# A forgetting-attention stage reordered into a pipeline over pairs of heads

## The chip, the core and the metric

The kernel runs on one core of one Trainium2 chip. The metric is the device time of one execution in microseconds. A core has TensorE (PE, matmuls; its weight loads are shown apart as PEld), VectorE (DVE), ScalarE (ACT), GpSimd (POOL) and SyncE (SP, which issues the weight loads here). Every engine works through its own program in order; semaphores order the engines among each other.

## The reference

The program computes a block of two layers (feed-forward, mixer, feed-forward) and then a second block of two layers. The mixer of the first block's second layer is the one that matters here, forgetting attention with 16 heads of 64, 512 tokens and 1024 features:

```python
proj = h @ w_in                                   # w_in (D, 3D+H)
q, k, v, f_logit = jnp.split(proj, [d_, 2 * d_, 3 * d_], axis=-1)
q = rms_norm(q.reshape(b_, s_, FOX_HEADS, FOX_HEAD_DIM), q_gain) * (FOX_HEAD_DIM ** -0.5)
k = rms_norm(k.reshape(b_, s_, FOX_HEADS, FOX_HEAD_DIM), k_gain)
cum_f = jnp.cumsum(jax.nn.log_sigmoid((f_logit + b_f).astype(jnp.float32)), axis=1)
# per head, causal: s = q k^T + cum_f[q] - cum_f[k]; p = softmax(s); o = p v
return o @ w_o
```

## The kernel before, in words

Activations lie transposed: a chunk is 128 features (one pair of heads) by 512 tokens. To keep float32 accuracy a matrix product is made of three matmuls per 128 x 128 tile of weights, high times high, high times low, low times high; `products` (line 1603) issues them, 24 for a *unit*, which is one 128-column slice of weights over all eight chunks of h. SyncE loads the slices into four slots (`load`, 436). ScalarE copies a slice to the high part `w_hi` (`convert`, 629), VectorE subtracts to get `w_lo` (`convert`, 1015). There are two buffers of each, so the weights of unit u + 2 are converted when unit u is done. The order of work is the order in which each engine's program is written; there is no planner.

The Fox stage (`fox`, at 530, 816, 1514 and 1964) has four steps, one after the other, each for all 16 heads:

- Projections: 24 units for q, k and v in a loop of six steps (1965 to 1972) and one of 16 columns for the forget gate. The first two units run together, paced by the chunks of h as the norm makes them (`first_pair`, 1617). ScalarE copies each bank to `work` (822).
- v is transposed into token rows (1975 to 1982; copied by 835); VectorE and ScalarE make the cumulative gate (1523 to 1532, 828 to 832).
- `small_norms` (1710, 710, 1175): VectorE squares a chunk (1166), TensorE sums it over the 64 features of a head (1718), ScalarE takes Ln (723) and Exp (729) of the sums, VectorE scales (1188), then ScalarE makes the high part (708) and VectorE the low part (1172). It goes by groups of four chunks: four Ln, then four Exp. The high parts are written over h.
- `attention` (1724, 740, 1199): for each head four blocks of 128 queries. TensorE makes the scores of a block, four matmuls over 64 or 48 rows and one for the mask (1738 to 1747), into one of four banks; VectorE takes the maximum (1212); ScalarE the exp with its row sums (753). VectorE divides by the sums (1219, 1226). TensorE transposes the weights (1762), ScalarE and VectorE copy them (764, 1241), and TensorE multiplies them with v (1770). TensorE issues the scores of head h + 1 ahead of the outputs of head h. After an odd head the pair's output is split into a high part (773) and a low part (1247), which lie over h.

Then `output_product` (1791) multiplies with w_o once the last pair's parts are ready, and the residual is added.

Of the kernel before, what the change touches and what calls it, by code (L numbers as in the profile page):

```python
# [89 lines left out]
def build(nc, A, out):  # L90
    ctx = ExitStack()
    with ctx:
# [198 lines left out]
        def rk(i):  # L291
# [110 lines left out]
        def fox_attention():  # L402
            heads = []
            for h in range(16):
                r = slice((h % 2) * 64, (h % 2) * 64 + 64)
                c = h // 2
                v = [wk(16 + c)[:, t * P + (h % 2) * 64:t * P + (h % 2) * 64 + 64] for t in range(TB)]
                maps = [((chunk(h_hi, c)[r], rk(c)[r]), (chunk(h_lo, c)[r], rk(8 + c)[r]))]
                heads.append(dict(maps=maps, v=v, bias=h))
            return dict(heads=heads, causal=True, p=lambda h, a: wk(FOX_P + 4 * (h % 2), 4),  # L410
                        pt=lambda kc: wk(FOX_T + kc), split=lambda c: (chunk(h_hi, c), chunk(h_lo, c)), plain=None)
# [21 lines left out]
        def _(sp):  # L433
# [96 lines left out]
            def fox():  # L530
                w = A["fox_w_in"][0]

                def step(j):
                    for c in range(4):
                        load(columns(w, j * (4 * P) + c * P), c, j)
                looped(sp, 6, step)
                n.unit += 24
                loads([columns(w, 3 * D, 16)])
                loads([columns(A["fox_w_o"][0], d * P) for d in range(DC)])
# [86 lines left out]
        def _(act):  # L626
# [189 lines left out]
            def fox():  # L816
                def step(j):
                    for c in range(4):
                        convert(c + 2, j)
                        z = n.z + c  # L820
                        act.wait_ge(unit_done, 4 * j + n.unit + c + 1)
                        nc.scalar.activation(chunk(work, 4 * j + c), bank[z % 4][:], ACT.Copy).then_inc(z_ready, 1)
                looped(act, 6, step)
                n.unit += 24
                n.z += 24
                project([(wk(FOX_F), 16)])
# [12 lines left out]
                attention(fox_attention())  # L839
# [166 lines left out]
        def _(dve):  # L1006
# [507 lines left out]
            def fox(s):  # L1514
                def step(j):
                    for c in range(4):
                        convert(c + 2, j)
                looped(dve, 6, step)
                n.unit += 24
                n.z += 24  # L1520
                converts(1)
                n.z += 1
# [13 lines left out]
                for cum in fox_cum_low:  # L1536
                    split_low(*cum)
# [62 lines left out]
        def _(pe):  # L1600
# [363 lines left out]
            def fox():  # L1964
# [181 lines left out]
```

## Time and profile before

| what | us |
|---|---|
| median of three runs | 4431.83 |
| lowest and highest run | 4430.81, 4432.5 |
| span of the profiled execution, first to last instruction | 4428.0 |
| TensorE busy in it | 3972.1 (90%) |
| VectorE busy | 1926.5 (44%) |
| ScalarE busy | 1401.3 (32%) |
| GpSimd busy | 145.5 (3%) |
| mean granted clock of TensorE, as a share of the full one | 0.915 |

The profile gives no time of its own for the profiled execution beyond its span; what lies around a span is what a run's time has above it. The page puts 78% of the chain that ended last on TensorE, 9% on VectorE and 6% on ScalarE. A busy share of TensorE counts the time in which a matmul is in flight, at whichever clock was granted, so it has to be read beside the granted clock: 1.00 is 2.4 GHz and 0.50 is 1.2 GHz.

### The profile page before, as it was taken

To read this page: it belongs to the slowest core of one execution; us is meant where nothing else is said; L and a number is where in the kernel's file an instruction comes from. 1 tells how busy PE (TensorE), PEld (TensorE's weight loads), DVE (VectorE), ACT (ScalarE), POOL (GpSimd) and SP (SyncE) were. 2 spreads that over 40 slices of the span, in tenths; PEclk is the share of its full clock that TensorE was granted. 3 is DMA by queue.
4 is the path that set the end of the run, shared out by engine and by line. 5 is a ranking of instruction groups with operands and counts; after the bars stand their busy time and mean duration, and the time that the engine had idled before them with its cause. 6 is when DMAs were issued, how large, how long until landed. Compare 5 with 4: busy or idle time off the path is not lost.

```text
span 4428.0 us, 45107 instructions
## 1 busy us (share of the span) xinstructions
PE 3972.1 (90%) x16532; PEld 3063.7 (69%) x16532; DVE 1926.5 (44%) x2693; ACT 1401.3 (32%) x2072; POOL 145.5 (3%) x106
## 2 busy tenths in 40 slices
PE   6999599999999789999777789999987786998999
PEld 5887488878877347887344668778862465787887
DVE  6632775333332533333345554443335447444332
ACT  3222322232233533323333332332233333323221
POOL 1000200000000000000000000000001000000000
PEclk8999799999999689999887779999997885999999
DMA  7733376333333002333110113323330110232332
GB/s 258 240 113 88 106 254 208 93 89 95 94 89 89 0 1 79 97 95 113 29 34 5 43 38 96 91 86 96 95 97 5 34 44 5 76 99 78 99 93 88
DMA packets 626887, 390.79 MB, mean 88 GB/s; under 512 B 17088, under 2 KB 584256, under 8 KB 625600
## 3 DMA queue, kind: packets, MB, share of 16 engines
q1 hardware_dynamic: 621376, 376.82, 29.0%
q10 hardware_dynamic: 5376, 12.14, 0.8%
q8 instruction: 88, 1.44, 0.1%
q14 instruction: 47, 0.39, 0.0%
HBM read 386.81 MB, written 2.10 MB: 88 GB/s over the span
## 4 chain that ended last, share of the span: by engine, by line
PE 78%; DVE 9%; ACT 6%; issue 3%; DMA 2%; POOL 1%; SPq 0%; ACTq 0%; DVEq 0%; POOLq 0%
PE bank L1611 21%; PE bank L1613 21%; PE bank L1612 21%; PE bank L1770 3%; DMA work<-in_ada_w 1%; PE bank L1738 1%; ACT w_hi L638 1%; PE bank L1762 1%; PE bank L1718 1%; PE bank L1626 1%; DVE ada_acc L1039 1%; PE bank L1627 1%; PE bank L1628 1%; PE bank L1857 1%; PE bank L1637 1%
## 5 line engine op out<-in xcount | busy, mean ns | idle before, releaser
L1022 DVE TENSOR_TENSOR w_lo<-stage,w_hi 128x1024 fp32r<-128x1024 f32 x587 | 720.3, 1227 | 1825.5 <-ACT w_hi L638 1825.4
L1611 PE MATMUL bank<-h_hi,w_hi 128*128 128x512 f32 x3128 | 1229.2, 393 | 46.7 <-DVE h_lo L1274 32.3
L1613 PE MATMUL bank<-h_hi,w_lo 128*128 128x512 f32 x3128 | 1223.2, 391 | 0.0
L1612 PE MATMUL bank<-h_lo,w_hi 128*128 128x512 f32 x3128 | 1222.4, 391 | 0.0
L638 ACT ACTIVATE w_hi<-stage 128x1024 fp32r<-128x1024 f32 x587 | 622.0, 1060 | 1852.2 <-PE bank L1613 1761.8
L1611 PEld LDWEIGHTS bank<-h_hi,w_hi 128*128 128x128 f32 x3128 | 591.1, 189 | 178.0 <-DVE h_lo L1274 34.6
L1612 PEld LDWEIGHTS bank<-h_lo,w_hi 128*128 128x128 f32 x3128 | 591.3, 189 | 123.2 <-issue 1.4
L1613 PEld LDWEIGHTS bank<-h_hi,w_lo 128*128 128x128 f32 x3128 | 590.3, 189 | 124.3
L1613 PE MATMUL bank<-a_hi,w_lo 128*128 128x512 f32 x1056 | 410.8, 389 | 0.0
L1611 PE MATMUL bank<-a_hi,w_hi 128*128 128x512 f32 x1056 | 410.8, 389 | 0.0
L1612 PE MATMUL bank<-a_lo,w_hi 128*128 128x512 f32 x1056 | 410.8, 389 | 0.0
L1613 PEld LDWEIGHTS bank<-a_hi,w_lo 128*128 128x128 f32 x1056 | 198.2, 188 | 41.4
L1612 PEld LDWEIGHTS bank<-a_lo,w_hi 128*128 128x128 f32 x1056 | 198.2, 188 | 41.0
L1611 PEld LDWEIGHTS bank<-a_hi,w_hi 128*128 128x128 f32 x1056 | 198.2, 188 | 41.0
L1857 PE MATMUL bank<-work 64*128 64x128 f32 (+1 forms) x640 | 132.4, 457 | 75.8 <-DVE work L1397 43.1
L1857 PEld LDWEIGHTS bank<-work 64*128 64x128 f32 x640 | 117.5, 325 | 91.8 <-issue 45.1
L678 ACT ACTIVATE a_hi<-prod 128x512 f32 (+1 forms) x132 | 83.5, 632 | 265.0 <-DVE prod L1110 265.0
L753 ACT ACTIVATE work<-bank,nmax 128x512 f32<-128x512 f32 (+3 forms) x160 | 98.8, 622 | 163.1 <-DVE nmax L1212 163.0
L1117 DVE TENSOR_TENSOR a_lo<-prod,a_hi 128x512 f32 (+1 forms) x132 | 91.2, 691 | 105.6 <-ACT a_hi L678 105.6
L1762 PEld LDWEIGHTS bank<-consts,work 128*128 128x128 f32 x416 | 59.8, 177 | 95.6 <-issue 77.1
L1212 DVE TENSOR_REDUCE nmax<-bank 128x1 f32<-128x512 f32 (+3 forms) x160 | 93.0, 607 | 58.5 <-PE bank L1740 32.5
L1626 PE MATMUL bank<-h_hi,w_hi 128*128 128x512 f32 x144 | 64.5, 448 | 53.4 <-DVE h_lo L1070 53.4
(243 smaller groups left out, 3664.6 us busy)
## 6 DMA issues: line engine op xcount, KB each, us to landing
stage<-in_ffn_w_in SPq DMA_DIRECT2D x176, 512.0 KB, 3.9
stage<-in_w_in SPq DMA_DIRECT2D x108, 512.0 KB, 3.9
stage<-in_w_gate_up SPq DMA_DIRECT2D x88, 512.0 KB, 3.8
ada_stage<-in_ada_w SPq DMA_DIRECT2D x128, 256.0 KB, 4.4
work<-in_ada_w SPq DMA_DIRECT2D x128, 256.0 KB, 6.0
stage<-in_ffn_w_out SPq DMA_DIRECT2D x64, 512.0 KB, 4.1
stage<-in_w_down SPq DMA_DIRECT2D x32, 512.0 KB, 3.9
stage<-in_ffn_w_out SPq DMA_DIRECT2D x32, 384.0 KB, 3.4
```

The source lines that it names most:

```text
L638: nc.scalar.activation(w_hi[:, w * WORDS:(w + 1) * WORDS], stage[:, slot * WORDS:(slot + 1) * WORDS], ACT.Copy).then_inc(w_hi_ready, 1)
L753: nc.scalar.activation(at_["p"](h, a)[:, b * S:b * S + width], bank[b][:, 0:width], ACT.Exp, bias=nmax[:, col:col + 1], accum_out=rsum[:, ...
L1022: nc.vector.tensor_tensor(w_lo[:, w * WORDS:(w + 1) * WORDS], stage[:, slot * WORDS:(slot + 1) * WORDS], w_hi[:, w * WORDS:(w + 1) * WORDS ...
L1117: nc.vector.tensor_tensor(chunk(a_lo, 2 * j + c // 2), chunk(prod, p % 2), chunk(a_hi, 2 * j + c // 2).bitcast(F32), ALU.subtract).then_in ...
L1212: nc.vector.tensor_reduce(nmax[:, col:col + 1], bank[b][:, 0:width(b)], AX.X, ALU.max, negate=True).then_inc(nmax_ready, 1)
L1611: nc.tensor.matmul(dst, wh, chunk(hi, k), start=first and a == 0, stop=False)
L1612: nc.tensor.matmul(dst, wh, chunk(lo, k), start=False, stop=False)
L1613: ins = nc.tensor.matmul(dst, wl, chunk(hi, k), start=False, stop=last and a == len(ks) - 1)
L1626: nc.tensor.matmul(dst, wh, chunk(h_hi, k), start=k == 0, stop=False)
L1762: ins = nc.tensor.transpose(bank[4 + t % 2][:, b * P:(b + 1) * P], at_["p"](h, 0)[:, b * S + kc * P:b * S + (kc + 1) * P], ident)
L1770: ins = nc.tensor.matmul(ob[rows:rows + 64, lo:S], heads[h]["v"][kc], at_["pt"](kc)[:, lo:S], start=kc == 0, stop=kc == TB - 1)
L1857: ins = nc.tensor.matmul(dst, key, qt[r, qs[0]:qs[0] + qs[1]], start=True, stop=True)
```

## The change

The stage's four steps become one pipeline over the eight pairs of heads. The units are issued in the order f, q0, k0, v0, q1, and then k, v of pair c + 1 and q of pair c + 2 for each pair c. Each kind has two chunks of buffers. Between the units stand, for pair c, the scores and outputs of its two heads and the statistics, roots, norms, high and low parts of the next pair's chunks, one chunk at a time. Scores go through three banks instead of four, statistics and transposes of v share one bank, and after the first five all units share one. The outputs go to places of their own (`o_hi`, `o_lo`), so that h stays whole, and the output product waits for each pair's parts by itself. The loops over units are written out. The core of the diff follows; the bodies left out (exps, maxima, normalise, copies, scores, outputs) are those of `attention` for one head. In them, ScalarE's `copies` of an odd head ends with the high part of the pair's output, and VectorE's with its low part.

```diff
@@ -297,11 +297,28 @@
         POOL_Y = bank[4:6] + bank[0:4] + bank[6:8]
-        FOX_F, FOX_CUM, FOX_P, FOX_T = 24, 25, 28, 36
-        fox_norms = [dict(srcs=[wk(c)], ones=blk64, rows=P, scale=1.0 / 64,
-                          outs=[(wk(c), wk(c), sgain[:, 0:1] if c < 8 else vec[:, VEC["fox_k"]:VEC["fox_k"] + 1])],
-                          split=(wk(c), chunk(h_hi, c) if c < 8 else chunk(h_lo, c - 8), rk(c)))
-                     for c in range(16)]
+        FOX_Q, FOX_QH, FOX_K, FOX_KH, FOX_V, FOX_P, FOX_T, FOX_F, FOX_CUM = 0, 2, 4, 6, 8, 10, 18, 22, 23
+        fox_order = [("f", 0), ("q", 0), ("k", 0), ("v", 0), ("q", 1)]
+        for pair_ in range(DC - 1):
+            fox_order += [("k", pair_ + 1), ("v", pair_ + 1)] + ([("q", pair_ + 2)] if pair_ + 2 < DC else [])
+        fox_unit = {what: rel for rel, what in enumerate(fox_order)}
+        FOX_AT = {"q": FOX_Q, "k": FOX_K, "v": FOX_V}
+        def fox_bank(rel):
+            return bank[6 + (rel % 2 if rel < 5 else 0)]
...
+        def fox_head(h):
...
+                first_col = {"q": 0, "k": D, "v": 2 * D}
+                loads([columns(w, 3 * D, 16) if kind == "f" else columns(w, first_col[kind] + c * P)
+                       for kind, c in fox_order])
...
+                def evict(kind, c):
+                    rel = fox_unit[kind, c]
+                    convert(rel + 2)
+                    act.wait_ge(unit_done, n.unit + rel + 1)
+                    if kind == "f":
+                        nc.scalar.activation(wk(FOX_F)[0:16], fox_bank(rel)[0:16, :], ACT.Copy).then_inc(z_ready, 1)
+                        return
+                    if kind == "q" and c >= 2:
+                        act.wait_ge(score_ready, TB * (2 * c - 2))
+                    if kind == "k" and c >= 2:
+                        act.wait_ge(score_ready, TB * (2 * c - 2))
+                    if kind == "v" and c >= 2:
+                        act.wait_ge(head_done, 2 * c - 2)
+                    nc.scalar.activation(fox_raw(kind, c), fox_bank(rel)[:], ACT.Copy).then_inc(z_ready, 1)
+                def inverse_root(kind, c):
+                    item = 2 * c + (kind == "k")
+                    act.wait_ge(gsum_done, item + 1)
+                    if item >= 4:
+                        act.wait_ge(gnormed, item - 3)
+                    r = rbuf(item, P)
+                    nc.scalar.activation(r, bank[3][:], ACT.Ln, scale=1.0 / 64, bias=eps[:, 0:1]).then_inc(gln_ready, 1)
+                    act.wait_ge(gln_ready, item + 1)
+                    nc.scalar.activation(r, r, ACT.Exp, scale=-0.5).then_inc(grstd_ready, 1)
+                def high(kind, c):
+                    act.wait_ge(gnormed, 2 * c + (kind == "k") + 1)
+                    if c >= 2:
+                        act.wait_ge(score_ready, TB * (2 * c - 2))
+                    nc.scalar.activation(fox_high(kind, c), fox_raw(kind, c), ACT.Copy).then_inc(qk_hi_ready, 1)
+                def turned_v(c):
+                    act.wait_ge(v_turned, c + 1)
+                    nc.scalar.activation(fox_raw("v", c), bank[3][:], ACT.Copy).then_inc(v_ready, 1)
...
+                evict("f", 0)
+                evict("q", 0)
                 act.wait_ge(gate_steps, 1)
-                nc.scalar.activation(sg[0:16, 0:S], sg[0:16, 0:S], ACT.Exp).then_inc(gate_steps, 1)
+                nc.scalar.activation(prod[0:16, 0:S], prod[0:16, 0:S], ACT.Exp).then_inc(gate_steps, 1)
                 act.wait_ge(gate_steps, 2)
-                nc.scalar.activation(sg[0:16, 0:S], sg[0:16, 0:S], ACT.Ln, bias=ones[0:16, 0:1]) \
+                nc.scalar.activation(prod[0:16, 0:S], prod[0:16, 0:S], ACT.Ln, bias=ones[0:16, 0:1]) \
                     .then_inc(gate_steps, 1)
-                for c in range(DC):
-                    act.wait_ge(v_turned, c + 1)
-                    nc.scalar.activation(wk(16 + c), bank[4 + c % 2][:], ACT.Copy).then_inc(v_ready, 1)
-                small_norms(fox_norms)
+                evict("k", 0)
+                inverse_root("q", 0)
+                evict("v", 0)
+                inverse_root("k", 0)
+                turned_v(0)
+                high("q", 0)
                 for cum in fox_cum_high:
                     split_high(cum_ready, 1, *cum)
-                attention(fox_attention())
+                high("k", 0)
+                evict("q", 1)
+                exps(0)
+                inverse_root("q", 1)
+                for c in range(DC):
+                    exps(2 * c + 1)
+                    if c + 1 < DC:
+                        evict("k", c + 1)
+                    copies(2 * c)
+                    if c + 1 < DC:
+                        high("q", c + 1)
+                        inverse_root("k", c + 1)
+                        evict("v", c + 1)
+                        turned_v(c + 1)
+                        high("k", c + 1)
+                        exps(2 * c + 2)
+                    if c + 2 < DC:
+                        evict("q", c + 2)
+                    copies(2 * c + 1)
+                    if c + 2 < DC:
+                        inverse_root("q", c + 2)
...
+                for c in range(DC):
+                    normalise(2 * c)
+                    maxima(2 * c + 1)
+                    if c + 1 < DC:
+                        low_weights("k", c + 1)
+                        squared("k", c + 1)
+                    copies(2 * c)
+                    if c + 1 < DC:
+                        low_of("q", c + 1)
+                        normed("k", c + 1)
+                        low_weights("v", c + 1)
+                        low_of("k", c + 1)
+                    normalise(2 * c + 1)
+                    if c + 1 < DC:
+                        maxima(2 * c + 2)
+                    if c + 2 < DC:
+                        low_weights("q", c + 2)
+                        squared("q", c + 2)
+                    copies(2 * c + 1)
+                    if c + 2 < DC:
+                        normed("q", c + 2)
...
+                def unit(kind, c):
+                    rel = fox_unit[kind, c]
+                    pe.wait_ge(z_ready, rel - 1 if rel < 5 else rel)
+                    products(fox_bank(rel)[:], rel, range(DC), h_hi, h_lo, True, True)
+                def stat(kind, c):
+                    item = 2 * c + (kind == "k")
+                    pe.wait_ge(gsq_ready, item + 1)
+                    if item:
+                        pe.wait_ge(gln_ready, item)
+                    if kind == "q" and c:
+                        pe.wait_ge(v_ready, c)
+                    nc.tensor.matmul(bank[3][:], blk64, chunk(sq, item % 2), start=True, stop=True) \
+                        .then_inc(gsum_done, 1)
+                def turn_v(c):
+                    pe.wait_ge(z_ready, fox_unit["v", c] + 1)
+                    pe.wait_ge(gln_ready, 2 * c + 2)
+                    for t in range(TB):
+                        ins = nc.tensor.transpose(bank[3][:, t * P:(t + 1) * P], fox_raw("v", c)[:, t * P:(t + 1) * P],
+                                                  ident)
+                    ins.then_inc(v_turned, 1)
+                def scores(h):
+                    if h % 2 == 0:
+                        pe.wait_ge(qk_ready, 4 + h)
...
+                        if e >= 3:
+                            pe.wait_ge(exp_ready, e - 2)
...
+                first_pair([bank[6][:], bank[7][:]], (16, P))
+                unit("k", 0)
+                stat("q", 0)
+                unit("v", 0)
+                stat("k", 0)
+                turn_v(0)
+                unit("q", 1)
+                scores(0)
+                stat("q", 1)
                 for c in range(DC):
-                    pe.wait_ge(z_ready, n.z - 9 + c + 1)
-                    if c >= 2:
-                        pe.wait_ge(v_ready, c - 1)
-                    for t in range(TB):
-                        ins = nc.tensor.transpose(bank[4 + c % 2][:, t * P:(t + 1) * P],
-                                                  wk(16 + c)[:, t * P:(t + 1) * P], ident)
-                    ins.then_inc(v_turned, 1)
-                pe.wait_ge(v_ready, DC)
-                small_norms(fox_norms)
-                n.qk += 18
-                pe.wait_ge(qk_ready, n.qk)
-                attention(fox_attention())
-                pe.wait_ge(o_ready, n.opair)
-                output_product(h_hi, h_lo)
+                    scores(2 * c + 1)
+                    if c + 1 < DC:
+                        unit("k", c + 1)
+                    outputs(2 * c)
+                    if c + 1 < DC:
+                        stat("k", c + 1)
+                        unit("v", c + 1)
+                        turn_v(c + 1)
+                        scores(2 * c + 2)
+                    if c + 2 < DC:
+                        unit("q", c + 2)
+                    outputs(2 * c + 1)
+                    if c + 2 < DC:
+                        stat("q", c + 2)
...
+                output_product(o_hi, o_lo, o_ready, 0)
```

## Rows read from the trace of the kernel before

**Rows 1.** Busy time by stretch: stretch, length, each engine's busy time, granted clock, DMA.
```profile
1286.80:1426.90 140.10, 138.27 (x600) 113.98 (x601) 38.59 (x37) 41.30 (x54) 0.00 (x0) 0.99 0.31 87
1426.90:1481.50 54.60, 25.13 (x65) 11.16 (x64) 38.05 (x60) 45.88 (x70) 0.00 (x0) 0.72 0.04 11
1481.50:1660.10 178.60, 161.29 (x608) 85.53 (x608) 69.85 (x185) 56.87 (x168) 0.00 (x0) 0.78 0.00 1
```
**Rows 2.** Timeline of TensorE: start, length, engine, line, operation, tiles, [idle before, releaser].
```profile
1481.50 0.47 PE L1738 MATMUL bank<-h_lo,h_hi 64*128 64x128 f32 x1 [15.62 <-DVE work_r L1172]
```
**Rows 3.** Timeline of ScalarE and VectorE in the projections, 1405 to 1418.
```profile
1410.71 1.06 ACT L638 ACTIVATE w_hi<-stage 128x1024 fp32r<-128x1024 f32 x1 [3.90 <-PE bank L1613]
1411.68 0.58 ACT L822 ACTIVATE work<-bank 128x512 f32 x1
...
1416.15 1.06 ACT L638 ACTIVATE w_hi<-stage 128x1024 fp32r<-128x1024 f32 x1 [3.90 <-PE bank L1613]
...
1411.81 1.23 DVE L1022 TENSOR_TENSOR w_lo<-stage,w_hi 128x1024 fp32r<-128x1024 f32 x1 [4.21 <-ACT w_hi L638]
```
**Rows 4.** Groups by line, ScalarE, 1426.9 to 1481.5: busy us, mean ns | idle before.
```profile
L723 ACT ACTIVATE sg<-bank,eps 128x512 f32<-128x512 f32 x8 | 5.2, 685 | 1.4 <-PE bank L1718 1.4
...
L729 ACT ACT_TABLE_LOAD x4 | 5.1, 1283 | 0.1
L729 ACT ACTIVATE sg<-sg 128x512 f32<-128x512 f32 x8 | 4.6, 621 | 0.0
```
**Rows 5.** Groups by line, VectorE, 1426.9 to 1481.5.
```profile
L1172 DVE TENSOR_TENSOR work_r<-work,h_hi 128x512 fp32r<-128x512 f32 x8 | 5.0, 684 | 0.0
...
L1188 DVE SCALAR_TENSOR_TENSOR work<-work,sgain,sg 128x512 f32<-128x512 f32 x4 | 2.8, 749 | 0.1
```
**Rows 6.** Timeline of TensorE, one head at the granted clock 1.00, 1623 to 1634.
```profile
1623.03 0.32 PE L1738 MATMUL bank<-h_lo,h_hi 64*128 64x128 f32 x1
...
1625.67 0.50 PE L1738 MATMUL bank<-h_lo,h_hi 64*128 64x512 f32 x1
...
1626.86 0.94 PE L1762 MATMUL bank<-consts,work 128*128 128x128 f32 x7
1629.11 1.07 PE L1770 MATMUL bank<-work 128*64 128x512 f32 x2 [1.31 <-ACT work L764]
...
1632.35 0.33 PE L1738 MATMUL bank<-h_lo,h_hi 64*128 64x128 f32 x1
```
**Rows 7.** Timeline of VectorE and ScalarE in the same stretch.
```profile
1624.37 0.17 DVE L1219 RECIPROCAL rinv<-rsum 128x4 f32<-128x4 f32 x1
...
1625.77 1.08 DVE L1212 TENSOR_REDUCE nmax<-bank 128x1 f32<-128x128 f32 x3
...
1626.45 0.20 ACT L753 ACTIVATION_READ_ACCUMULATOR work<-bank,nmax 128x1 f32 x1
```
**Rows 8.** Chain that ended last, 1426 to 1484: start, length, what.
```profile
1440.00 3.91 PE bank L1718 x8
```
**Rows 9.** The page's DMA issues: size each, median us from issue to landing.
```profile
stage<-in_ffn_w_in SPq DMA_DIRECT2D x176, 512.0 KB, 3.9
```
**Rows 10.** Busy time by stretch of 4 us, columns as in rows 1.
```profile
1286.00:1290.00 4.00, 3.16 (x8) 2.52 (x9) 3.89 (x6) 2.01 (x3) 0.00 (x0) 0.50 0.00 0
1290.00:1294.00 4.00, 4.00 (x18) 3.29 (x17) 3.90 (x7) 2.13 (x3) 0.00 (x0) 0.91 0.02 4
...
1298.00:1302.00 4.00, 2.21 (x10) 1.51 (x10) 1.50 (x2) 2.79 (x4) 0.00 (x0) 1.00 0.00 0
1302.00:1306.00 4.00, 4.00 (x19) 3.30 (x18) 0.95 (x1) 0.19 (x1) 0.00 (x0) 1.00 0.76 204
...
1430.00:1434.00 4.00, 0.00 (x0) 0.00 (x0) 1.24 (x3) 2.87 (x4) 0.00 (x0) 0.58 0.45 131
1434.00:1438.00 4.00, 3.53 (x16) 2.88 (x16) 3.60 (x7) 2.54 (x6) 0.00 (x0) 0.56 0.00 0
```
**Rows 11.** Timeline of TensorE at the granted clock 0.50, 1486 to 1490.
```profile
1488.15 0.47 PE L1738 MATMUL bank<-h_lo,h_hi 64*128 64x128 f32 x1
```

More of the change, by code:

```diff
@@ L840, in fox @@
+                n.unit += len(fox_order)
+                n.z += len(fox_order)
+                n.item += 2 * DC
+                n.square += 2 * DC
+                n.block += TB * 2 * DC
+                n.turn += TB * 2 * DC
+                n.head += 2 * DC
+                n.opair += DC
                 output_product()
@@ new lines, in low_of, with maxima @@
+                def low_of(kind, c):
+                    low(fox_raw(kind, c), fox_high(kind, c), fox_low(kind, c))
+                def maxima(h):
+                    for b in range(TB):
+                        e = h * TB + b
+                        col = (h % 2) * 8 + b
+                        dve.wait_ge(score_ready, e + 1)
+                        nc.vector.tensor_reduce(nmax[:, col:col + 1], bank[e % 3][:, 0:(b + 1) * P], AX.X, ALU.max,
+                                                negate=True).then_inc(nmax_ready, 1)
@@ L1538, in fox @@
+                n.unit += len(fox_order)
+                n.z += len(fox_order)
+                n.item += 2 * DC
+                n.square += 2 * DC
+                n.block += TB * 2 * DC
+                n.turn += TB * 2 * DC
+                n.head += 2 * DC
+                n.opair += DC
                 coefficients(s)
-                attention(fox_attention())
                 output_product()
@@ L1961, in mix @@
                 n.merge += 32
[L1962 removed]
+                output_product(m_hi, m_lo, m_ready, DC * l)
             def fox():
[L1965 to L1971 removed]
@@ new lines, in outputs, with turn, weigh @@
+                def outputs(h):
+                    pe.wait_ge(p_scaled, (h + 1) * TB)
+                    head = fox_head(h)
+                    rows = (h % 2) * 64
+                    c = h // 2
+                    def turn(kc):
+                        t = 4 * h + kc
+                        if t >= 2:
+                            pe.wait_ge(pt_ready[t % 2], t // 2)
+                        for b in range(kc, TB):
+                            ins = nc.tensor.transpose(bank[4 + t % 2][:, b * P:(b + 1) * P],
+                                                      head["p"][:, b * S + kc * P:b * S + (kc + 1) * P], ident)
+                        ins.then_inc(turned, 1)
+                    def weigh(kc):
+                        t = 4 * h + kc
+                        pe.wait_ge(pt_ready[t % 2], t // 2 + 1)
+                        ins = nc.tensor.matmul(bank[7][rows:rows + 64, kc * P:S], head["v"][kc],
+                                               fox_pt(kc)[:, kc * P:S], start=kc == 0, stop=kc == TB - 1)
+                        if kc == TB - 1:
+                            ins.then_inc(head_done, 1)
+                    if h % 2 == 0:
+                        pe.wait_ge(v_ready, c + 1)
+                        if c:
+                            pe.wait_ge(o_ready, c)
+                    turn(0)
+                    for kc in range(1, TB):
+                        turn(kc)
+                        weigh(kc - 1)
+                    weigh(TB - 1)
@@ L1991, in _ @@
+                n.unit += len(fox_order)
+                n.z += len(fox_order)
+                n.item += 2 * DC
+                n.square += 2 * DC
+                n.block += TB * 2 * DC
+                n.turn += TB * 2 * DC
+                n.head += 2 * DC
+                n.opair += DC
+                n.qk += 2 * DC + 2
+                output_product(o_hi, o_lo, o_ready, 0)
             pe.wait_ge(consts_loaded, 48)
```

178 lines of the change are left out of this document (118 added, 60 removed).

## The prediction

> **What bounds the kernel now.** I read the page, then the busy time by stretch, then the timeline and the groups of the Fox stage. The page's chain lies on TensorE for most of the span, so only what TensorE does or waits for in the Fox stage can pay. The stage has three stretches that the change touches [rows 1]. In the projections TensorE is full at a granted clock of 0.99. In the 54.6 us of v transposes, gate and norms it is busy for 25.1 us; the first score matmul finds TensorE idle for 15.6 us behind VectorE's last low part [rows 2]. The 178.6 us of attention look full, but at a clock of 0.78. Per pair of heads that makes 24 projection units x 5.44 / 8 = 16.3, 54.6 / 8 = 6.8 and 178.6 / 8 = 22.3, together **45.4 us**. The output product is not changed.
>
> **Durations.** A unit of 24 matmuls takes 5.44 us (1416.15 - 1410.71); converting the weights after it and copying its bank takes ScalarE 1.55 us, the low weights VectorE 1.23 us more [rows 3]. One root costs ScalarE Ln 0.69 + Exp 0.62 + two table loads of 1.28 [rows 4]; norm and low part cost VectorE 0.75 and 0.68, the square I take at 0.7 like the latter [rows 5]. A head at the full clock: three score blocks 2.64 us, the fourth 1.15, two transposed rows 0.93, 1.3 us idle until ScalarE's copy, then 3.2 us to the next head; 9.3 in all, 8.0 without the wait [rows 6]. Normalising takes 1.40 us before the first maximum can start, and from there the first exp is out 0.88 us later [rows 7]. A sum of squares is 3.91 / 8 = 0.49 us [rows 8]. ScalarE's other 512-column copies I take at 0.6, as the bank's copy [rows 3].
>
> **The change, one pair in the steady state, at the full clock.** TensorE's order is: statistics of q, scores(odd), unit k, outputs(even), statistics of k, unit v, v transposes, scores(even), unit q, outputs(odd). Count from the end of the previous odd head's outputs.
>
> A, scores(odd). TensorE does the statistics and three blocks until 3.25. The fourth reuses a bank of three, so it waits for the first block's exp. That exp stands behind the whole root of q, because both engines are in order: ScalarE copies the output pair (0.6), loads the Ln table (1.28), Ln (0.69), loads Exp (1.28), Exp (0.62); VectorE then norms q (0.75), normalises the even head (1.40), takes the maximum, exp (0.88). With some 0.2 of handovers that is 7.7, so TensorE idles **4.45 us**; the fourth block ends at 8.85. Unit k until 14.3.
>
> B, outputs(even). Two transposes end at 15.2, but ScalarE must first convert weights and empty k's bank (1.55) before its copy (0.6): idle **1.3**. VectorE's low weights, square and copy (1.23 + 0.7 + 0.6) come out just as the second product needs them. Outputs and statistics of k end at 20.25, unit v at 25.7.
>
> C, scores(even). The transposes of v wait for v's bank (1.55 and a handover): idle **1.65**; 0.6 of transposes; then ScalarE's copy of v (0.6), k's high part (0.6) and VectorE's low part (0.7), all ahead of the scores: idle **2.05**. Scores 3.8, until 33.75; unit q until 39.2.
>
> D, outputs(odd): as B, idle **1.3**, until 44.7.
>
> So a period is **44.7 us** against 45.4: 34.0 us of work and 10.75 of new waits. The 54.6 us without units become waits inside the pairs. Roots of single chunks replace groups of four: before, Exp was loaded four times for 16 roots [rows 4] and Ln about as often; afterwards each root loads both, and those of q stand in A.
>
> Ends. The first pair of units ends at 1299.8, as before. From there to the fourth block of scores(1): w_lo 1.8, units k and v 10.9, statistics 1.0, waiting for k's root 3.2, v transposes 0.6, unit q 5.4, scores(0) 4.0 with 1.2 for its first exp, scores(1) 3.8 with 5.75 (root of q and the fourth exp of head 0): 37.7 plus 0.4 of handovers, so 1337.9. Six periods: 268.2. Then k, outputs, v and C of the last pair 24.9, and three heads' outputs and the last scores without units 21.5: output product at 1652.5 instead of 1660.1, **-7.6 us**, if TensorE keeps the full clock throughout.
>
> The eviction loop written out, the 33 weight loads in new order (one takes 3.9 us [rows 9] and is issued two units or more ahead), the other places of o_hi and o_lo, and the output product starting on finished chunks I cost at nothing: the units between cover the loads, and without that cover a unit would wait 3.9.
>
> **The clock.** After 1.8 us idle between full units (2.21 busy of 4) the clock stayed at 1.00; in the longer idle, of which 1430 to 1434 is a part, it fell to half (1.2 of 2.4 GHz): 0.58 over four microseconds is 3.4 us at half [rows 10]. It came back 3.9 us after TensorE restarted at 1286.8 (3.16 busy of 4, then 0.91 over the next four), and 3.1 us after 1434.4. Scores at half take 6.65 us instead of 3.8 (1481.50 to 1488.15) [rows 2, 11]. The waits I price from below at nothing (1.8 us held the clock; a gain is excluded, since the sum is already at the full clock) and from above at half clock in all four segments. A is nearest to the falling row: half speed for 3.1 to 3.9 us costs half of it, 1.8. C has 3.7 idle in 4.3, its parts near the holding row, its whole near the falling one; I take the fall, somewhat into the scores: 2.4 of the 2.85, and 1.8 in unit q: 4.2. B and D, with 1.3, hold. That is 6.0 a pair, 36.0 over six; two such waits ahead of the pairs 3.6; at the end C 4.2, and three heads at the old mean of 11.2 instead of 9.3 cost 5.7 less what their waits hide, 3.8. Together 47.6. **Sum: -7.6 + 47.6 = +40.0 us.**
>
> The Trainium skill speaks against such a layout: by "TensorE: Matmul & The Clock Gate", section "HAM oscillation — how this bites in real kernels", a loop that waits between bursts pays the clock's return at every burst. The rows at 1286 to 1294 and 1434 agree for long waits, the row at 1298 does not for a short one; by that rule for every wait the sum would be that of rival 2, by the holding row for every wait that of rival 1.
>
> The loads are 1.28 us, and Ln starts at once after them [rows 4]. In "ScalarE: Activation LUTs", section "What ACT_TABLE_LOAD costs", each switch takes about 2.66 us with a drain; by that A would wait 2.8 us longer and eight pairs cost 22 us more. No drain shows here, and the trace decides.
>
> The profile's span is 4428.0 us; the runs lie 3.8 above it at the median, for what is around the span, so I add +40.0 to 4431.83: **4471.8 us**.
>
> **Rivals.** (1) Not slower: the clock holds. Full units stand on both sides of every wait, and 1.8 us held; against it, A is longer than what it held for, and scores alone did not bring the clock back. It decides if less than 7.6 us is lost in all, about 1 us a pair: -7.6, **4424**. (2) The clock falls in all four segments: A 2.8 with a slow fourth block, C 4.65, B and D 1.6 each for the outputs and 1.8 in the unit behind B: 12.5 a pair, 75, and 19 at the ends, -7.6: **4518**. For it: heads before had only 1.3 us of wait and 0.78. (3) Ln and Exp load nothing between them: A gives back 2.6 a pair, 21 us: **4451**. The loads in rows 4 speak against it. The Trainium skill would have it so: in "ScalarE: Activation LUTs", section "Table sets: the hidden batching unit", one set holds both; the trace of before disagrees. (4) It does not overlap, as the engines' orders chain a pair's steps: only if the walk above is wrong by several microseconds a pair; it widens the range.
>
> **How the numbers follow.** Forecast 0.64, clock holds 0.20, falls everywhere 0.12, no loads 0.04. A measurement here tells 0.2%, 8.9 us. Holding alone is -0.17%, on the edge between same and faster, so it gives 0.12 to faster and 0.08 to same; the low edge of the forecast (C holds: 4431.8 - 7.6 + 18, 4442) adds 0.05 to same; slower has 0.75. The range leaves out most of rival 2 and half of rival 1: 4423 to 4505.
>
> **What would show it.** Right: two table loads per root; the longest wait of TensorE in the pairs on the fourth score block, 4 to 5 us behind VectorE's maximum; waits of some 1.3 us on the copies; granted clock 0.50 at the start of units k and q and in the even scores; mean clock of the stretch near 0.85; 50 to 51 us a pair. Wrong: a clock over 0.95 between the units, a wait in A under 2 us, or units that wait for weights.

## The result and the profile after

The changed kernel takes **4478.53 us** (median of 4 runs, 4477.6 to 4484.81), the kernel before 4432.16 in the same comparison (4 runs, 4430.81 to 4434.69): a ratio of 1.0101, 95% interval 1.0087 to 1.0116. It is slower by 46.4 us, where +40.0 was predicted. The span grew from 4428.0 to 4475.5 us. Later runs were made on other chips beside the kernel before, so experiments are compared by their ratio to it, and by the length of the Fox stage in their traces.

The page of the changed kernel, its span, busy times and chain:

```profile
span 4475.5 us, 45050 instructions
...
PE 3994.7 (89%) x16532; PEld 3084.7 (69%) x16532; DVE 1925.8 (43%) x2693; ACT 1434.1 (32%) x2096; POOL 144.8 (3%) x106
...
PE 78%; DVE 9%; ACT 6%; issue 4%; DMA 2%; POOL 1%; SPq 0%; ACTq 0%; DVEq 0%; POOLq 0%
```

The page hardly moved. VectorE has the work it had; ScalarE has 33 us more. The groups of ScalarE by line in the Fox stage, 1286 to 1710, show that most of it is table loads:

```profile
L855 ACT ACT_TABLE_LOAD x16 | 20.5, 1283 | 0.3
L853 ACT ACT_TABLE_LOAD x15 | 19.2, 1283 | 0.3
```

These are 31 loads for 16 roots, where Exp had four before [rows 4]. Now the busy time by stretch (columns as in [rows 1]), the whole Fox stage up to the first matmul of the output product:

```profile
1286.29:1710.41 424.12, 345.55 (x1273) 230.03 (x1273) 144.95 (x279) 176.31 (x315) 0.00 (x0) 0.83 0.11 31
```

The stage took 373.3 us before (the three rows of [rows 1] added), 424.1 now: +50.8, while the rest of the program is 3.3 shorter. TensorE is busy for 345.6 us of it, against 324.7 before (138.27 + 25.13 + 161.29); idle time rose from 48.6 to 78.6. So the pairs do not hide the waits, they repeat them; and the same number of matmuls takes 20.9 us more, most of it by the clock: TensorE is busy at the half clock for 128 us of the stage, against 90 before. The waits of TensorE in the stage, by who ended them (us in all, times, longest):

```profile
PE bank L2187 <- ACT work L875: 27.5, 9, 3.9
PE bank L2214 <- ACT work L885: 19.9, 16, 1.4
PE bank L2187 <- DVE work_r L1631: 13.5, 7, 1.9
PE bank L2171 <- ACT work L845: 11.8, 7, 1.7
```

In this order they are A (the fourth score block, behind the exp), B and D (the outputs, behind ScalarE's copy), and the two of C (scores behind k's low part, transposes of v behind v's eviction). Every one was in the forecast. One of A and each of C's in TensorE's timeline, behind one of D:

```profile
1433.41 1.07 PE L2214 MATMUL bank<-work 128*64 128x512 f32 x2 [1.42 <-ACT work L885]
...
1444.28 0.79 PE L2187 MATMUL bank<-work_r 64*128 64x512 f32 x1 [3.88 <-ACT work L875]
...
1467.85 0.66 PE L2171 MATMUL bank<-consts,work 128*128 128x128 f32 x4 [1.69 <-ACT work L845]
...
1470.43 0.32 PE L2187 MATMUL bank<-work_r 64*128 64x128 f32 x1 [1.93 <-DVE work_r L1631]
```

The chain that ended last, 1437 to 1445 (start, length, what; pieces under 0.3 us and issue left out), shows what A waits for: Ln's table, Ln, Exp's table, Exp, the norm, normalising the even head, and only then the exp that frees the bank:

```profile
1437.37 1.28 ACT L853
1438.66 0.69 ACT prod L853
1439.37 1.28 ACT L855
1440.66 0.64 ACT prod L855
1441.33 0.75 DVE work L1626
1442.20 1.27 DVE work L1651 x4
1443.77 0.47 ACT work L875 x2
1444.28 0.79 PE bank L2187
```

And the clock through one pair, in stretches of 4 us (columns as in [rows 1]):

```profile
1432.00:1436.00 4.00, 2.59 (x8) 0.89 (x9) 2.36 (x4) 1.75 (x4) 0.00 (x0) 1.00 0.25 69
1436.00:1440.00 4.00, 4.00 (x20) 2.39 (x19) 0.92 (x2) 3.20 (x4) 0.00 (x0) 1.00 0.21 62
1440.00:1444.00 4.00, 0.41 (x3) 0.10 (x1) 2.64 (x9) 1.51 (x3) 0.00 (x0) 0.57 0.00 0
1444.00:1448.00 4.00, 3.72 (x9) 2.58 (x10) 1.17 (x3) 1.91 (x8) 0.00 (x0) 0.50 0.00 0
1448.00:1452.00 4.00, 4.00 (x13) 3.11 (x13) 0.00 (x0) 0.12 (x2) 0.00 (x0) 0.65 0.00 0
1452.00:1456.00 4.00, 2.92 (x17) 2.27 (x15) 0.66 (x1) 1.74 (x3) 0.00 (x0) 1.00 0.01 2
...
1468.00:1472.00 4.00, 2.07 (x13) 1.69 (x12) 2.82 (x8) 1.11 (x2) 0.00 (x0) 0.91 0.46 131
1472.00:1476.00 4.00, 4.00 (x12) 2.52 (x11) 0.98 (x2) 1.70 (x6) 0.00 (x0) 0.50 0.00 0
1476.00:1480.00 4.00, 4.00 (x11) 2.96 (x11) 0.69 (x1) 0.78 (x2) 0.00 (x0) 0.50 0.00 0
```

TensorE is at 1.2 GHz twice in the pair, from the wait of A into unit k, and from the scores of C into unit q. The waits of 1.42 us in D, from 1432.0, and in B, from 1454.9, pass at 1.00.

### The profile page after: what moved, and what is told of

Same layout as the page of the kernel before. It is cut to its first block, busy times and chain, and to the rows that moved or that the text cites. A ratio compares the mean times of both kernels' runs of the same rounds, so it can differ in the third digit from the quotient of the medians.

```text
span 4475.5 us, 45050 instructions
## 1 busy us (share of the span) xinstructions
PE 3994.7 (89%) x16532; PEld 3084.7 (69%) x16532; DVE 1925.8 (43%) x2693; ACT 1434.1 (32%) x2096; POOL 144.8 (3%) x106
## 4 chain that ended last, share of the span: by engine, by line
PE 78%; DVE 9%; ACT 6%; issue 4%; DMA 2%; POOL 1%; SPq 0%; ACTq 0%; DVEq 0%; POOLq 0%
PE bank L1797 21%; PE bank L1798 21%; PE bank L1799 21%; PE bank L1956 1%; DMA work<-in_ada_w 1%; ACT w_hi L652 1%; DVE ada_acc L1134 1%; PE bank L2214 1%; PE bank L1812 1%; PE bank L1813 1%; PE bank L1814 1%; PE bank L1904 1%; PE bank L2043 1%; PE bank L1823 1%; PE bank L2049 1%
## 5 line engine op out<-in xcount | busy, mean ns | idle before, releaser
L1798 PE MATMUL bank<-h_lo,w_hi 128*128 128x512 f32 x3064 | 1208.5, 394 | 0.0
L1799 PE MATMUL bank<-h_hi,w_lo 128*128 128x512 f32 x3064 | 1207.2, 394 | 0.0
L601 POOL TENSOR_TENSOR ssum<-ssum,sq 128x512 f32<-128x512 f32 x60 | 90.1, 1502 | 492.1 <-ACT sq L662 490.5
L662 ACT ACTIVATE sq<-x_t 128x512 f32<-128x512 f32 x80 | 50.5, 632 | 154.3 <-DVE x_t L1191 139.0
```

The lines of the kernel that those rows point to most:

```text
L601: nc.gpsimd.tensor_tensor(ssum[:], ssum[:], chunk(sq, d % 2), ALU.add).then_inc(ss_added, 1)
L662: nc.scalar.activation(chunk(sq, d % 2), chunk(x, d + per * i), ACT.Square).then_inc(sq_ready, 1)
L1798: nc.tensor.matmul(dst, wh, chunk(lo, k), start=False, stop=False)
L1799: ins = nc.tensor.matmul(dst, wl, chunk(hi, k), start=False, stop=last and a == len(ks) - 1)
```

## The experiments

Ten kernels were run, in three groups, each group with its own runs of the kernel before. The length in the last column is that of the Fox stage in the profiled execution, first projection matmul to first matmul of the output product.

| kernel | median us | ratio to before, 95% interval | Fox stage |
|---|---|---|---|
| before, in the first comparison and the three groups | 4432.16; 4437.71, 4438.73, 4439.81 | 1 | 373.3 |
| changed | 4478.53 | 1.0101 (1.0087 to 1.0116) | 424.1 |
| fill_a | 4469.5 | 1.0071 (1.0050 to 1.0091) | 409.9 |
| fill_c | 4457.18 | 1.0047 (1.0033 to 1.0062) | 403.0 |
| order_a | 4447.58 | 1.0018 (1.0007 to 1.0030) | 393.3 |
| order_c | 4424.95 | 0.9969 (0.9955 to 0.9984) | 368.3 |
| split_bd | 4459.68 | 1.0048 (1.0031 to 1.0064) | 408.2 |
| no_tables | 4468.68 | 1.0067 (1.0042 to 1.0093) | 409.3 |
| order_ac | 4401.1 | 0.9900 (0.9863 to 0.9937) | 346.8 |
| order_all | 4375.31 | 0.9858 (0.9832 to 0.9884) | 316.5 |
| order_all2 | 4376.69 | 0.9857 (0.9835 to 0.9880) | 320.4 |
| half_k | 4390.34 | 0.9893 (0.9867 to 0.9920) | 334.6 |

**fill_a and fill_c: the same waits, without TensorE standing idle.** Extra matmuls, whose results are overwritten, fill the wait of A (15 of them) or those of C (6 and 8).

```diff
@@ fill_a, in scores
+                        if h % 2 and h < 14 and b == 3:
+                            fill(bank[6], 15)
                         if e >= 3:
                             pe.wait_ge(exp_ready, e - 2)
@@ fill_c, in turn_v and ahead of the even scores
+                    pe.wait_ge(gln_ready, 2 * c + 2)
+                    if c:
+                        fill(bank[3], 6)
                     pe.wait_ge(z_ready, fox_unit["v", c] + 1)
-                    pe.wait_ge(gln_ready, 2 * c + 2)
...
                         turn_v(c + 1)
+                        fill(bank[6], 8)
                         scores(2 * c + 2)
```

> Edit: in the odd heads 1 to 13, TensorE issues 15 extra matmuls (512 columns, 3.4 us at the full clock) into a bank nobody reads, ahead of the fourth score block, where the changed kernel has it idle for 3.88 us. Nothing else moves, the wait itself stays. Theory (the idle wait brings the clock down, and that slows the fourth block and unit k): the fourth block goes from 2.05 us to 1.15, unit k from a mean of 7.5 us to 5.6, together 2.8 us in each of seven pairs, about 20 us faster than the changed kernel, 4458 us. Rival (the clock falls through the score matmuls' own shape, or unit k is slow for another reason than the clock): fourth block still 2.0, unit k still over 7, time within 5 us of 4478.

> Edit: from pair 1 on, TensorE issues 6 extra matmuls (1.4 us) ahead of the transposes of v and 8 (1.8 us) between them and the even scores, into banks nobody reads then, where it idles for 1.69 and 1.93 us. Theory (these two waits together bring the clock down): the even scores go from a mean of 6.0 us to 3.8 and unit q from 7.4 to 5.6, 4.0 us in each of about six and a half pairs, some 25 us faster than the changed kernel, 4453 us. Rival (each wait is short enough for the clock, and it is the scores that bring it down): scores still near 6, time within 5 us of 4478.

The timeline of TensorE in fill_a and its clock in stretches of 4 us (TensorE's columns alone):

```profile
1437.64 3.65 PE L2177 MATMUL bank<-h_hi 128*128 128x512 f32 x15
1441.71 0.49 PE L2193 MATMUL bank<-work_r 64*128 64x512 f32 x1 [0.42 <-ACT work L875]
...
1440.00:1444.00 4.00, 3.58 (x16) 1.00 0.02 4
...
1464.00:1468.00 4.00, 3.08 (x11) 0.50 0.47 131
1468.00:1472.00 4.00, 4.00 (x12) 0.50 0.00 0
1472.00:1476.00 4.00, 4.00 (x11) 0.50 0.00 0
```

With the wait filled the clock holds in A: the fourth block takes 1.17 us instead of 2.05, unit k 5.57 instead of some 7.5. That is A's clock, measured apart from its wait: 2.8 us a pair. The stage gained 14 us, not the 20 or so that seven pairs of A's clock make. Most of the rest is the first pair: the clock was down there from 1326.6 to 1340.2, before A was reached, so the fill itself took 5.67 us and nothing was gained. C stayed slow (its last three rows here are the longest of seven stretches) and cost 0.2 us a pair more. In fill_c the even scores went from some 5.9 to 3.81 us and unit q to 5.57 in some pairs, 7.15 in others. So the clock's loss is a separate price, for it goes while the wait's place stays. The fill is made of matmuls of 128 rows and 512 columns, so these two runs don't tell whether the idle time or the kind of work ahead brings the clock down.

**order_a and order_c: the waits taken away by order alone.** order_a moves the root and norm of q behind the odd head's exps and maxima. order_c issues the even scores ahead of the transposes of v, and on ScalarE and VectorE k's parts and the next maxima ahead of v's.

```diff
@@ ScalarE and, with normed for inverse_root, VectorE: order_a
-                inverse_root("q", 1)
                 for c in range(DC):
                     exps(2 * c + 1)
                     if c + 1 < DC:
+                        inverse_root("q", c + 1)
                         evict("k", c + 1)
...
-                    if c + 2 < DC:
-                        inverse_root("q", c + 2)
@@ ScalarE: order_c
-                        evict("v", c + 1)
-                        turned_v(c + 1)
                         high("k", c + 1)
+                        evict("v", c + 1)
                         exps(2 * c + 2)
+                        turned_v(c + 1)
@@ VectorE: order_c
-                        low_weights("v", c + 1)
                         low_of("k", c + 1)
                     normalise(2 * c + 1)
                     if c + 1 < DC:
                         maxima(2 * c + 2)
+                        low_weights("v", c + 1)
@@ TensorE: order_c
-                        turn_v(c + 1)
                         scores(2 * c + 2)
+                        turn_v(c + 1)
```

> Edit: ScalarE takes the root of the next pair's q after the odd head's exps instead of before them, and VectorE norms it after the odd head's maxima; same instructions. Theory (the fourth score block waits for the first exp, which stands behind the root with its two table loads): its wait goes from 3.88 us to about 0.5, and the clock stays up: 3.4 + 2.8 us in each of seven or eight pairs, about 45 us faster than the changed kernel, 4433 us. Rival 1 (the clock does not depend on this wait): only 3.4 a pair, about 25 us, 4453 us. Rival 2 (the root then delays the emptying of k's bank and the outputs of the even head instead): under 10 us, over 4468 us.

> Edit: TensorE issues the even scores straight after unit v and the transposes of v after them; ScalarE makes k's high part before it empties v's bank and copies the turned v after the exps; VectorE makes k's low part and normalises before the low weights that v's bank releases. Same instructions. Theory (the even scores need only k, and both waits ahead of them go): 3.6 us of waits, 2.2 us of scores and 1.9 us of unit q at the half clock, 7.7 us in each of seven pairs, about 50 us faster than the changed kernel, 4428 us. Rival (a new wait of the even scores on the exps, behind the emptying of v's bank, takes the place): under 25 us, over 4453 us.

In order_a the wait of 3.88 is gone, and the stage is 30.8 us shorter: between the theory's 45 and rival 1's 25, and 25.5 of it is the wait (27.5 in A's group before, 2.0 now). Unit k still takes 6.8 us and the odd scores 4.1, so about 1.6 us a pair of A's clock stayed. TensorE's clock in order_a, from the odd scores on (TensorE's columns alone):

```profile
1433.00:1437.00 4.00, 4.00 (x20) 1.00 0.16 48
1437.00:1441.00 4.00, 4.00 (x13) 0.61 0.00 0
1441.00:1445.00 4.00, 4.00 (x19) 0.96 0.00 0
```

TensorE is busy for 4.00 of each 4 us, and the clock falls all the same: the wait was not A's whole cause. In order_c both waits of C are gone, and with them the clock's loss there. Its busy time by stretch, the even scores, unit q and the whole stage:

```profile
1451.59:1455.42 3.83, 3.83 (x21) 2.71 (x21) 2.12 (x6) 2.95 (x8) 0.00 (x0) 1.00 0.00 0
1455.79:1461.33 5.54, 5.54 (x27) 4.54 (x26) 1.66 (x2) 1.27 (x3) 0.00 (x0) 1.00 0.35 95
...
1288.46:1656.81 368.35, 314.37 (x1272) 210.20 (x1272) 144.69 (x279) 175.48 (x315) 0.00 (x0) 0.90 0.13 36
```

The stage is 55.8 us shorter, 8.0 for each of the seven pairs: 3.6 of waits, and most of the rest the clock. The theory's 50 us are met, and its rival is out. This one move makes the change pay, by a little: 0.9969 of the kernel before.

**no_tables: what the loads cost.** Ln and Exp of the root become plain copies.

```diff
-                    nc.scalar.activation(r, bank[3][:], ACT.Ln, scale=1.0 / 64, bias=eps[:, 0:1]).then_inc(gln_ready, 1)
+                    nc.scalar.activation(r, bank[3][:], ACT.Copy).then_inc(gln_ready, 1)
...
-                    nc.scalar.activation(r, r, ACT.Exp, scale=-0.5).then_inc(grstd_ready, 1)
+                    nc.scalar.activation(r, r, ACT.Copy).then_inc(grstd_ready, 1)
```

> Leaves out the inverse root: its Ln and Exp are two plain copies, so no table is loaded for the roots; everything else is the changed kernel's. Theory: two table loads of 1.28 us stand in A's chain, so the wait of 3.88 us ahead of the fourth score block of odd heads falls to about 1.3; B, C and D stay as they are (1.42, 1.69 and 1.93), since the root of k stands behind other work. Over seven pairs 18 us, and 6 more if the fourth block runs at the full clock: about 4455 to 4460 us (ratio 1.005 to 1.006). Rival: A waits for VectorE's norm and maxima, or for ScalarE's queue, and the loads lie beside other work; then the wait stays above 3 us and the time within 5 us of the changed kernel's.

A's wait in the timeline of TensorE:

```profile
1432.20 0.79 PE L2187 MATMUL bank<-work_r 64*128 64x512 f32 x1 [1.65 <-ACT work L875]
```

The loads are worth 2.2 us of the 3.88, and 14.8 us of the stage, all of it wait: the fourth block still takes 2.06 us and unit k 7.7. The rival is out. So is the hope that the fourth block would run at full clock behind a shorter wait: 1.65 us in A go with the half clock, 1.42 in B and D don't. Still, this is no threshold between the two: in order_a the clock fell after the odd scores with no wait at all.

**split_bd: the copies ahead of the outputs.** `outputs` and `copies` are cut in two, so that the first two transposed rows and their copies stand ahead of the unit.

```diff
                     scores(2 * c + 1)
+                    outputs(2 * c, 0)
                     if c + 1 < DC:
                         unit("k", c + 1)
-                    outputs(2 * c)
+                    outputs(2 * c, 1)
...
```

> Only B and D are changed: the first two transposed rows of a head and their copies stand ahead of the unit that precedes the outputs, so the copies run beside the unit. Theory: the waits of 1.42 us ahead of the first product of a head go (19.9 us in all over 16 heads), nothing else changes, the clock never fell there: about 4458 us (ratio 1.0057). A's wait stays at 3.9, because its chain starts at the end of the odd head's outputs. Rival: the wait is not the copy's place but ScalarE's total load in the pair, so the wait turns up again at the second or third product or lengthens A and C; then 4470 to 4480 (1.009 or more).

The waits of TensorE in the Fox stage of split_bd, the score blocks and the products of the outputs:

```profile
PE bank L2191 <- ACT work L875: 30.1, 9, 4.9
...
PE bank L2219 <- DVE work L1662: 3.5, 13, 0.3
...
PE bank L2219 <- ACT work L885: 1.6, 3, 0.7
```

The waits on ScalarE's copies fell from 19.9 us to 1.6. Some of it turned up elsewhere, as the rival had it, but little: 3.5 us at the last product and 2.6 more in A's group, all of it in the first pair (its longest is 4.9). The stage is 15.9 us shorter.

**order_ac and order_all: do the gains add?** All edits are those shown; order_all has the three.

> Both moves at once: the root and norm of q behind the odd head's exps and maxima (A), and the even scores ahead of the v transposes, with k's high part ahead of v's eviction (C). Theory: A's wait (3.88 us in the changed kernel) and C's two waits (1.69 and 1.93) all go, scores of both heads take about 3.8 to 4.1 us, unit q 5.5; unit k stays at 6.8, since in the run with A's move alone the clock still fell there for 3.4 us with no long wait ahead of it. The two moves touch different waits, so their gains add: 0.83% and 1.32% of the run, 95 us, to about 4384 us (ratio about 0.988), a period near 39 us. Rival: one ScalarE queue paces the pair, and what is taken from A comes back as a wait elsewhere in the pair; then the time stays near that of C's move alone, 4425 (0.997).

> All three: A's move, C's move, and the first two transposed rows ahead of the unit. Theory: no wait over 0.5 us of TensorE is left in the pairs, and the period is the 34.0 us of work plus what the clock costs at unit k (1.4) and some handovers, 36 to 37 us; from 52.5 that is 16 us over seven pairs, 110, to about 4365 us (ratio about 0.985), below the kernel before. Rival 1: ScalarE, which is busy for some 20 to 25 us of each pair with its copies, exps, roots and table loads, becomes the bound; then waits of 2 us and more on exps or copies come back and the time is no lower than that of the two moves alone, 4384. Rival 2: with less idle time the clock falls nowhere: unit k at 5.5, 4355.

The stage loses 30.8 by A's order, 55.8 by C's, 15.9 by the split: 102.5 in all. order_ac loses 77.4 of 86.6, a little short of its theory, though 0.988 lies inside its interval: in the pair from 1444 to 1470 unit q takes 6.97 and unit k 8.14 us, so the clock still fell ahead of both. Unit q shows that the falls are not independent of each other. In order_c it takes 5.54 us in every pair; in order_ac, where only A's order differs, it takes 6.95 to 7.02 in four of six. order_all loses 107.6. The gains nearly add, and what was taken from one wait did not come back in another. The waits of TensorE in the Fox stage of order_all, and then its busy time by stretch (odd scores, then unit k, then a whole pair, from unit v to unit v, and the whole stage):

```profile
PE bank L2215 <- DVE work L1660: 3.5, 13, 0.3
...
PE bank L2215 <- ACT work L885: 2.4, 3, 1.4
PE bank L2187 <- ACT work L875: 2.3, 3, 1.1
```

```profile
1442.00:1446.00 4.00, 4.00 (x20) 2.54 (x20) 2.84 (x9) 1.51 (x5) 0.00 (x0) 1.00 0.44 127
1446.00:1450.00 4.00, 4.00 (x17) 3.18 (x16) 1.55 (x3) 2.88 (x6) 0.00 (x0) 0.62 0.03 6
...
1496.46:1532.24 35.78, 35.23 (x158) 23.39 (x157) 16.16 (x32) 20.90 (x38) 0.00 (x0) 1.00 0.16 46
...
1286.22:1602.70 316.48, 302.79 (x1272) 202.15 (x1273) 144.83 (x279) 174.89 (x315) 0.00 (x0) 0.95 0.15 42
```

TensorE stands idle for 13.7 us instead of 78.6, at a mean clock of 0.95 instead of 0.83. order_all takes 4375.31 us, ratio 0.9858: 1.4% below the kernel before and 2.4% below the changed one. Rival 1, ScalarE as the bound, is out. One fall is left in each of the first five pairs, from the end of the odd scores into unit k, with TensorE busy throughout. In the last two units k, at 1522.3 and 1558.1, the clock holds and the unit takes 5.65 us, though the instructions and their order are the same. order_all2 shows the same two.

**half_k: what is that last fall?** Half of unit k is put between the odd head's outputs and the odd head's scores of order_all.

```diff
+                    if c + 1 < DC:
+                        half_unit("k", c + 1, 0)
                     scores(2 * c + 1)
                     outputs(2 * c, 0)
                     if c + 1 < DC:
-                        unit("k", c + 1)
+                        half_unit("k", c + 1, 1)
```

> The kernel with all three moves again, beside the next one on the same chip: the mean of its first runs was 4375 us (ratio 0.986). Both theories expect the same here, 4365 to 4380, with unit k at 6.7 us in each pair (half clock for some 3.4 us from the end of the odd head's scores), since TensorE's order is not changed.

> All three moves, and the first 12 of the 24 matmuls of unit k stand between the odd head's outputs (with q's statistics) and the odd head's scores; no wait is added or removed. Theory: in the pairs the clock falls after outputs and scores of a head in a row, some 10 us without a full-height unit of 512 columns in between, busy or not; with half a unit between them it holds, both halves run at 2.75 us, and seven pairs give back 1.2 to 1.3 each: 9 us less than the kernel without it (ratio about 0.984). Rival: the scores alone, 64 rows high, bring the clock down; then the second half of unit k runs at half clock, 4 us or more, and the time is that of the kernel without it, within 3 us.

A miss for both. order_all came out as before. half_k is 13.7 us slower, not 9 faster and not equal. Its timeline shows new waits in each of the seven pairs, as half a unit no longer covers the copies; TensorE is idle for 21.9 us of the stage, against 13.4 in order_all2:

```profile
1436.14 0.65 PE L2221 MATMUL bank<-work 128*64 128x256 f32 x2 [0.65 <-ACT work L885]
1437.44 0.43 PE L2221 MATMUL bank<-work 128*64 128x128 f32 x2 [0.66 <-DVE work L1660]
```

The second half of unit k takes 2.9 us in two pairs and 3.3 to 3.9 in five, and in three pairs the clock now falls in the even scores, which order_all runs at 1.00. So neither "a half unit ahead keeps it" nor "the scores alone bring it down" was borne out, and the cause of the last fall stays open.

## Why the prediction was right, and which terms were off

The forecast held: slower, +46.4 us against +40.0, by repeated waits and the half clock.

- **The period.** The fourth block of scores(1) ends at 1341.4 (1341.5 by the walk with its prologue's clock). From there to unit k of the last pair are six periods in 315.4 us, 52.6 each, against 50.7. This is the whole miss of the stage: 1.87 more in each of six, 11.2 us. What follows takes 53.7 us against 54.4.
- **Waits.** A 3.88 for 4.45; B and D 1.42 for 1.3; C 1.69 + 1.93 for 1.65 + 2.05. Together 10.3 a pair for 10.75. The walk along the engines' orders gave them all within 0.6 us.
- **Clock in C.** Even scores take 5.94 and unit q 7.37 us on average over the pairs: 2.1 + 1.9 = 4.1 lost against the full clock (rounded after adding), for 4.2.
- **Clock in A: the first mis-sized term.** The prediction took 1.8, half speed for 3.1 to 3.9 us after the wait, "nearest to the falling row". Measured are 0.9 in the fourth block (2.05 for 1.15) and 2.1 in unit k (7.53 on average for 5.44), 3.0 a pair. The half clock lasted from 1440.6 to 1450.8 in the pair shown, 6.5 us past the restart at 1444.28 (4.4 to 7.5 in the six pairs). It had also come only 0.2 us after TensorE stopped, at 1440.41 (0.2 to 3.4 us into the wait in the six pairs). order_a and no_tables show why the step failed: the price was hung on the length of the wait, but the fall came with a wait of 1.65 us as with one of 3.88, and for a shorter time with none. The two sides of the fall (columns as in [rows 1]):

```profile
1440.00:1440.60 0.60, 0.41 (x3) 0.10 (x1) 0.00 (x0) 0.60 (x1) 0.00 (x0) 0.99 0.00 0
1440.60:1444.20 3.60, 0.00 (x0) 0.00 (x0) 2.84 (x9) 1.11 (x5) 0.00 (x0) 0.50 0.00 0
```

- **Statistics of q and k: the second one.** [Rows 8] has 3.91 us for eight records of line 1718, and the prediction divided by eight. In the trace there are 32 such records for 16 sums in either kernel, two to a float32 matmul; one sum takes 1.1 us, not 0.49. Two of them add about 1.0 us a pair: from q's statistics to the third block's end 3.76 for 3.25, k's statistics and unit v 6.41 for 5.93. Together: -0.4 in the waits, +1.2 in A's clock, -0.1 in C's, +1.0 here, and 0.2 spread over the other steps: the 1.9 of the period.
- **The rest of the program** I costed at nothing; the profiled executions show it 3.3 us shorter (span less Fox stage: 4054.7 before, 4051.4 after). The output product's start on finished chunks did not make it: from its first matmul to its last it takes 53.48 us before and 53.49 after. Of the 3.3 us, 2.8 lie behind it and the rest ahead of the stage, and in the ten experiments, which differ from the changed kernel in the Fox stage alone, the rest of the program takes from 4052.6 to 4062.7. So the 3.3 is no more than that spread, and that it hid part of the miss was luck.
- **Loads at nothing.** Right: no unit waits for weights in the waits of the stage, beside the one of 1.9 us ahead of unit k0 that was in the walk.
- **Rivals.** That the clock holds is out: 0.83 over the stage. That it falls in all four segments is out: the waits of B and D pass at 1.00. By the Trainium skill, "TensorE: Matmul & The Clock Gate", section "HAM oscillation — how this bites in real kernels", a loop with a long wait behind each burst pays the clock's return every time. A's 3.88 us in the changed kernel agrees; C's two, of 1.69 and 1.93, are shorter and pay too, B's and D's, of 1.42, don't, and in order_a the clock falls in A without a wait. That Ln and Exp share a table is out: 31 loads for 16 roots. A load shows no drain: Ln starts 0.01 us after its load (1437.37 + 1.28, then 1438.66), and the two took 2.2 us out of A's wait, near the 2.57 of 2 x 1.28. The Trainium skill, "ScalarE: Activation LUTs", section "What ACT_TABLE_LOAD costs", has about 2.66 us for each with its drain; the trace disagrees. That the orders chain a pair is true of A and C and was priced as such.

The experiments add what the sum could not tell: a pair at little more than its work was reachable. In order_all a pair takes 37.4 us with the fall at unit k and 35.8 where the clock held; TensorE's work in it is 35.2 us, the 34.0 of the sum and what the statistics and the other steps had been priced too low. The pipeline was sound, and the order inside a pair was what lost.

## What to carry to other kernels

Interleaving stages hides a wait only if the waiting instruction's whole chain runs beside other work. Walk each in-order queue for the instruction that frees TensorE, and ask what stands ahead of it that isn't needed yet: here a root with two table loads ahead of an exp, and an eviction of v ahead of k's high part. Price the clock apart from the wait: here it cost about as much as the waits it came with, 3.0 beside 3.9 in A and 4.1 beside 3.6 in C. And count a trace's records per instruction before dividing a busy time by them.

## What was not expected of the hardware

TensorE's clock fell with TensorE fully busy: in order_a from about 1437.9 and in order_all from about 1447 on, at 4.00 of 4 us busy, after the outputs and the odd scores of a head. The even scores, which follow straight on a full unit in order_c and order_all, ran at 1.00. A busy share alone does not tell whether the clock will hold. Nor do the instructions and their order alone: order_all's last two units k ran at 1.00, the five before them did not. And a fall depends on what happens elsewhere in the pair: unit q held the full clock in order_c and lost it again in four of six pairs of order_ac, where only A's order was changed. What decides it was not isolated here.
